# Three or four weight groups run chunk by chunk behind a norm, in the transposition banks too, and no barrier ahead of a feed-forward part

## The diff under test

`first_pair` becomes `first_groups` over a list of banks: two as before at the neighbourhood attention and at the output projection of block two, three at the head of a gated feed-forward part (acc and trp[0], with the fourth group in trp[1] right behind), four at block one's attention (acc and trp). The readers of these banks follow; for the first round of a feed-forward part they are unrolled out of the loop. `begin` ahead of a feed-forward part is gone on ScalarE and the vector engine (the one around the parameter load of a layer's first part stays).

```diff
-            def first_pair(n, rnd, gp):
+            def first_groups(n, rnd, gp, banks):
                 for j in range(2):
                     pe.wait_ge(evacuated[j], gp)
-                    pe.wait_ge(split_done, rnd * SLOTS + (j + 1))
+                pe.wait_ge(split_done, rnd * SLOTS + len(banks))
                 for k in range(NC):
                     pe.wait_ge(op_hi, n * NC + (k + 1))
                     w = slice(k * P, (k + 1) * P)
-                    for j in range(2):
-                        pe.matmul(acc[j][:, :], wH[:, j, w], opH[:, k, :], start=k == 0, stop=False)
-                        pe.matmul(acc[j][:, :], wL[:, j, w], opH[:, k, :], start=False, stop=False)
-                for j in range(2):
+                    for j, bank in enumerate(banks):
+                        pe.matmul(bank[:, :], wH[:, j, w], opH[:, k, :], start=k == 0, stop=False)
+                        pe.matmul(bank[:, :], wL[:, j, w], opH[:, k, :], start=False, stop=False)
+                for j, bank in enumerate(banks):
                     for k in range(NC):
                         pe.wait_ge(op_lo, n * NC + (k + 1))
-                        mm = pe.matmul(acc[j][:, :], wH[:, j, k * P:(k + 1) * P], opL[:, k, :],
+                        mm = pe.matmul(bank[:, :], wH[:, j, k * P:(k + 1) * P], opL[:, k, :],
                                        start=False, stop=k == NC - 1)
                     mm.then_inc(pieces_done, 1)
...
-                first_pair(layer * SPLITS1, layer * ROUNDS1, gp)
-                rest_of(pieces(("w", "g", "p0", "p1")))
+                first_groups(layer * SPLITS1, layer * ROUNDS1, gp, acc + trp)
+                rest_of(pieces(("p0", "p1")))
                 for i, name, to in ((1, "s", trp[0]), (2, "w", trp[1]), (3, "g", outp)):
-                    landed(name)
+                    landed("w")
+                    landed("g")
...
-                        first_pair(split, rounds, gps)
-                        for j in range(2, SLOTS):
-                            group(j, rounds, gps)
+                        first_groups(split, rounds, gps, acc + trp[0:1])
+                        product(SLOTS - 1, rounds, trp[1])
...
-                    copy(to, acc[m % 2][:, :], scale).then_inc(evacuated[m % 2], 1)
+                    src = trp[m % 2] if name in "wg" else acc[m % 2]
+                    copy(to, src[:, :], scale).then_inc(evacuated[m % 2], 1)
...
             def ffn(stage, rounds, count, m, at, which):
-                begin(act, stage)
+                def gate(r, j, src):
+                    settle(act, (pieces_done, r * SLOTS + rounds * SLOTS + 2 * j + 1),
+                           *[(evacuated[1], r * 2 + count)][j:])
+                    act.activation(evac[:, j, :], src[:, :], ACT.Silu).then_inc(evacuated[0], 1)
+                    act.drain().then_inc(silu_ready, 1)
                 act.preload_act_table(ACT.Silu)
-                for r_gu, n in zip(R_GU, PARTS2):
-                    with act.Fori(0, r_gu) as r:
+                for part, (r_gu, n) in enumerate(zip(R_GU, PARTS2)):
+                    if part == 0:
+                        for j, src in enumerate((acc[0], trp[0])):
+                            gate(0, j, src)
+                    with act.Fori(1 if part == 0 else 0, r_gu) as r:
                         for j in range(2):
-...
+                            gate(r, j, acc[0])
...
             def ffn(stage, rounds, silu, m, which, at, par_at=None):
-                begin(dve, stage)
+                def hidden(r, j, src):
+                    split(r + rounds, 2 * j)
+                    dve.wait_ge(silu_ready, silu + r * 2 + j + 1)
+                    dve.wait_ge(pieces_done, r * SLOTS + rounds * SLOTS + 2 * j + 2)
+                    dve.scalar_tensor_tensor(raw[:, j, :], src[:, :], 0.5, evac[:, j, :], ALU.mult,
+                                             ALU.mult).then_inc(evacuated[1], 1)
...
+                    split(r + rounds, 2 * j + 1)
                 for part, (r_gu, n) in enumerate(zip(R_GU, PARTS2)):
-                    with dve.Fori(0, r_gu) as r:
+                    if part == 0:
+                        for j, src in enumerate((acc[1], trp[1])):
+                            hidden(0, j, src)
+                    with dve.Fori(1 if part == 0 else 0, r_gu) as r:
                         for j in range(2):
...
+                            hidden(r, j, acc[1])
```

More of the change, by code:

```diff
@@ L867, in fills @@
                         yield from na_piece(layer, n)
-                first_pair(layer * SPLITS2 + SPLIT_B2, layer * ROUNDS2 + (ROUND_B2 + ROUND_NA), gp)
+                first_groups(layer * SPLITS2 + SPLIT_B2, layer * ROUNDS2 + (ROUND_B2 + ROUND_NA), gp, acc)
                 rest_of(na_piece(layer, 2))
@@ L959, in _ @@
                 neighbourhood(layer)
-                first_pair(layer * SPLITS2 + (SPLIT_B2 + 1), rounds + ROUND_OUT2, gps + GP_OUT2)
+                first_groups(layer * SPLITS2 + (SPLIT_B2 + 1), rounds + ROUND_OUT2, gps + GP_OUT2, acc)
                 for d in range(2, NC):
@@ L1305, in ffn @@
             def ffn(stage, rounds, count, m, at, which):
-                begin(act, stage)
-                act.preload_act_table(ACT.Silu)
-                for r_gu, n in zip(R_GU, PARTS2):
-                    with act.Fori(0, r_gu) as r:
+                def gate(r, j, src):
[3 more added lines that the diff above has]
+                    act.drain().then_inc(silu_ready, 1)
+                act.preload_act_table(ACT.Silu)
+                for part, (r_gu, n) in enumerate(zip(R_GU, PARTS2)):
[3 more added lines that the diff above has]
+                    with act.Fori(1 if part == 0 else 0, r_gu) as r:
                         for j in range(2):
[L1313 to L1316, removed]
+                            gate(r, j, acc[0])
                     rounds, count = rounds + r_gu + R_DOWN, count + n + NC // 2
@@ L1911, in hidden_tile @@
             def hidden_tile(a, tile):
+                if isinstance(tile, int):
+                    return a[:, tile, :]
                 return a[:, bass.ds(tile, 1), :].rearrange("p a s -> p (a s)")
@@ L1919, in ffn @@
             def ffn(stage, rounds, silu, m, which, at, par_at=None):
-                begin(dve, stage)
+                def hidden(r, j, src):
[4 more added lines that the diff above has]
+                                             ALU.mult).then_inc(evacuated[1], 1)
+                    dve.drain()
+                    tile = r * 2 + j
+                    dve.tensor_copy(hidden_tile(hidH, tile), raw[:, j, :])
+                    dve.drain()
+                    hidden_low(tile, raw[:, j, :])
+                    split(r + rounds, 2 * j + 1)
                 for part, (r_gu, n) in enumerate(zip(R_GU, PARTS2)):
-                    with dve.Fori(0, r_gu) as r:
+                    if part == 0:
+                        for j, src in enumerate((acc[1], trp[1])):
+                            hidden(0, j, src)
+                    with dve.Fori(1 if part == 0 else 0, r_gu) as r:
                         for j in range(2):
[L1924 to L1935, removed]
+                            hidden(r, j, acc[1])
                     if part < len(PARTS2) - 1:
```

## The program it belongs to

```python
for layer in range(2):                                  # block one
    h = rmsnorm(x, norm_attn[layer])
    proj = h @ w_in[layer]                              # q, k, v of four kinds of attention
    mixed = concat(stick_breaking, moba, nsa, differential)      # 4 heads of 64 each
    x = x + mixed @ w_out[layer]
    h2 = rmsnorm(x, norm_mlp[layer])
    x = x + square(relu(h2 @ w_up[layer])) @ w_down[layer]       # 4096 wide
x = rmsnorm(x, final_norm)
for l in range(2):                                      # block two, D_FF_2 = 2816
    x = layer_norm(ALPHA * x + 0.5 * swiglu(x, ffn1...), ln_g[l, 0], ln_b[l, 0])
    y = concat(pool_mixer, gated_conv_mixer, neighbourhood_attention)(x @ w_in[l])
    x = layer_norm(ALPHA * x + y @ w_out[l], ln_g[l, 1], ln_b[l, 1])
    x = layer_norm(ALPHA * x + 0.5 * swiglu(x, ffn2...), ln_g[l, 2], ln_b[l, 2])
```

## Baseline

| | |
|---|---|
| time, median of 3 | 3441.76 us (3438.66 to 3442.86) |
| profiled execution | 3449.01 us, span 3447.0 us |
| granted TensorE clock, mean | 0.973 of full speed |
| TensorE matmul (PE) busy | 3264.0 us, 95% of the span |
| weight load (PEld) | 2574.5 us, 75% |
| vector engine (DVE) | 2055.4 us, 60% |
| ScalarE (ACT) | 725.2 us, 21% |
| GpSimd (POOL) | 264.3 us, 8% |
| chain that ended last | PE 85%, DVE 5%, ACT 3% |

### Its profile

How to read it: one execution, slowest core, us unless ns; L and a number is a source line. 1 busy time by engine, 2 the same in 40 slices (tenths; PEclk the granted TensorE clock), 3 DMA queues, 4 the chain that set the end, 5 groups by cost and what they waited for, 6 DMA issues and landing times.

```text
span 3447.0 us, 45238 instructions
## 1 busy us (share of the span) xinstructions
PE 3264.0 (95%) x15126; PEld 2574.5 (75%) x15126; DVE 2055.4 (60%) x3186; ACT 725.2 (21%) x1433; POOL 264.3 (8%) x208
## 2 busy tenths in 40 slices
PE   6989999999989999999998989999899989999996
PEld 4756788878656888788886768888688867768885
DVE  4576655564775555654557775445645477764546
ACT  3465300014654000100003330000200023220002
POOL 0000100020101000200002410000000014200001
PEclk8999999999999999999999999999899999999998
DMA  4311222224112222222222213222222222222221
GB/s 177 125 38 50 72 96 98 97 86 148 38 44 65 98 98 97 91 90 95 97 86 92 68 62 99 97 98 85 81 98 95 91 93 74 71 80 98 92 91 67
DMA packets 86304, 302.79 MB, mean 88 GB/s; under 512 B 9171, under 2 KB 9939, under 8 KB 85888
## 3 DMA queue, kind: packets, MB, share of 16 engines
q1 hardware_dynamic: 78576, 282.17, 24.8%
q10 hardware_dynamic: 7568, 18.55, 1.5%
HBM read 298.56 MB, written 6.06 MB: 88 GB/s over the span
## 4 chain that ended last, share of the span: by engine, by line
PE 85%; DVE 5%; DVEq 3%; issue 3%; ACT 3%; ACTq 1%; DMA 0%; POOLq 0%; PEldq 0%; POOL 0%; SPq 0%; PEld 0%
PE acc L476 19%; PE acc L477 19%; PE acc L478 19%; PE acc L562 3%; PE acc L563 3%; PE acc L564 3%; PE acc L805 2%; PE acc L807 2%; PE acc L806 2%; PE outp L742 2%; DVE wL L1424 1%; ACT big L982 1%; PE score L703 1%; DVEq L1423 1%; PE acc L522 1%
## 5 line engine op out<-in xcount | busy, mean ns | idle before, releaser
L1424 DVE TENSOR_TENSOR wL<-wraw,wH 128x1024 fp32r<-128x1024 f32 x460 | 605.6, 1316 | 36.6 <-issue 2.9
L476 PE MATMUL acc<-opH,wH 128*128 128x512 f32 x1344 | 524.4, 390 | 7.4 <-ACT big L1315 7.4
L477 PE MATMUL acc<-opL,wH 128*128 128x512 f32 x1344 | 524.0, 390 | 0.0
L478 PE MATMUL acc<-opH,wL 128*128 128x512 f32 x1344 | 523.8, 390 | 0.0
L476 PE MATMUL acc<-hidH,wH 128*128 128x512 f32 x1072 | 417.0, 389 | 0.0
L477 PE MATMUL acc<-hidL,wH 128*128 128x512 f32 x1072 | 417.0, 389 | 0.0
L478 PE MATMUL acc<-hidH,wL 128*128 128x512 f32 x1072 | 417.0, 389 | 0.0
L1422 DVE CAST wH<-wraw 128x1024 fp32r<-128x1024 f32 x460 | 326.1, 709 | 144.7 <-PE acc L478 128.3
L1315 ACT ACTIVATE big<-acc 128x512 f32<-128x512 f32 x88 | 52.9, 601 | 1199.1 <-PE acc L478 1197.9
L476 PEld LDWEIGHTS acc<-opH,wH 128*128 128x128 f32 x1344 | 253.0, 188 | 61.2 <-issue 8.7
L478 PEld LDWEIGHTS acc<-opH,wL 128*128 128x128 f32 x1344 | 253.0, 188 | 52.7
(11 more groups left out here) (274 smaller groups left out, 4772.8 us busy)
## 6 DMA issues: line engine op xcount, KB each, us to landing
wraw<-in_weights SPq DMA_DIRECT2D x508, 512.0 KB, 3.3
wraw<-in_weights SPq DMA_DIRECT2D x32, 384.0 KB, 2.9
big<-bias_scratch ACTq DMA_DIRECT2D x10, 512.0 KB, 3.6
bias_scratch<-bias_rows ACTq DMA_DIRECT2D x3, 1280.0 KB
big<-in_par ACTq DMA_DIRECT2D x2, 1536.0 KB, 7.2
big<-in_x SPq DMA_DIRECT2D x1, 2048.0 KB, 8.7
mixT<-bias_scratch ACTq DMA_DIRECT2D x2, 1024.0 KB, 5.1
out_x<-big ACTq DMA_DIRECT2D x4, 512.0 KB, 2.6
```

Source lines behind the costliest of these rows:

```text
L476: pe.matmul(accum[:, :], wH[:, slot, w], hi[:, k, :], start=k == 0, stop=False)
L477: pe.matmul(accum[:, :], wH[:, slot, w], lo[:, k, :], start=False, stop=False)
L478: mm = pe.matmul(accum[:, :], wL[:, slot, w], hi[:, k, :], start=False, stop=k == n - 1)
L1424: dve.tensor_tensor(wL[:, slot, :], wraw[:, slot, :], wH[:, slot, :].bitcast(F32), ALU.subtract).then_inc(split_done, 1)
```

## On the chip

The edit hardly moved the run time (-0.49%).

The changed kernel takes 3424.66 us (median of 5, 3423.61 to 3429.35) against 3442.86 us (median of 5); the ratio is 0.9951 with a 95% interval of 0.9939 to 0.9963: 0.5% faster, 18.2 us by the medians. The prediction was 3427.5 us.

What follows compares the result with a forecast made beforehand. TensorE bounds the kernel (95% of the span is matmul). Silu waits of 7.4 us and inner waits of 2.85 us at three heads make 16 us, taken as 14.3: 3427.5 us, range 3422 to 3435.

Steps and rivals of the forecast that it cites:

- the first head: Second feed-forward part of layer 0: three groups together end at 2078.6 instead of 2083.2, 4.6 us less.
- the wait for Silu: TensorE waiting for the first bank at feed-forward heads: three times, 7.4 us in all, at most 3.9.
- waits for chunks and low parts inside the head: Groups outrun chunks, then meet late low parts; 2.85 us at each of three heads, removed by running three groups.
- the sum: Silu waits and inner waits at three feed-forward heads: 16 us, taken as 14.3 for later clock rises.
- The barrier: Second part of layer 0: holds ACT until 2070.29, then Silu's table loads and TensorE waits 1.75 us.
- The attention: zero: Attention starts run their first pair and go on without a gap: zero gain.
- the route to a slower kernel: First attention bank released some 7 us later, uncovered in both layers, plus bunched evacuations: 3454 us; chance of slower 0.03.

## Looking back

### Why the prediction came out right, and where its gain was too small

The main cause: TensorE, busy 95% of the span, stood still or ran slowly at the heads of three gated feed-forward parts, and the change lets it work through. From the first matmul of a head to the 97th it took 28.18, 32.38 and 28.19 us before and 23.48, 23.33 and 23.40 us after, 18.5 us together; the time fell from 3442.86 to 3424.66 us.

- **Where TensorE stands still, and the first head.** The prediction worked out one head, the second part of layer 0: eight matmuls at the low clock, then 88 that follow each other at 0.227 us, 4.6 us less than before. Measured: 4.70 us. The other second part gave 4.79.
- **Two sources.** The prediction counted the wait for Silu (7.4 us in three places) and waits for chunks and low parts inside the head (2.85 us in each). With two groups together as before, but the third and fourth in the transposition banks, the heads gained 11.1 us of the 18.5 and the kernel took 3428.7 us. The remaining 7.4 us of the heads come from running three groups together; by the times of the two kernels it is 4.0 us.
- **The step that was mis-sized: the sum.** The prediction had 16 us from the waits in the profile before and took it down to 14.3, because the waits inside a head are smaller where the clock rises later. That step was right: counted matmul by matmul against 0.227 us, the inner waits before were 2.7 us in the first of the three heads, where eight matmuls went slow, and 1.5 and 2.3 us in the others, where ten did: 6.5 us, where three times 2.85 had been counted. What the sum lacked is in the first part of layer 1: its wait of 3.9 us was charged at 3.9, but behind it the granted clock was 0.50 for 6.13 us, in which 14 matmuls issued that take 3.18 us at the full clock. Removing the wait also removed 2.95 us of slow work, and with the inner waits and a shorter slow spell at its start this head gave 9.05 us.
- **What was luck.** About 1.0 us of the 18.5 is that the slow spells at the start of the middle and last of the three heads were shorter in the changed kernel's profile. With the same groups and the barriers put back the middle head took 24.78 us instead of 23.33. That heads and time agree to 0.3 us is luck too, as executions of the changed kernel lie 5.7 us apart. The measured 3424.66 us lies inside the range of 3422 to 3435 us, on its lower side.
- **The barrier.** The prediction named it as what holds ACT ahead of Silu's table. That holds for the two second parts of the kernel before: with the barriers alone taken away the waits for Silu fell from 7.4 to 4.7 us, and the kernel took 3440.2 us, 3.2 us less and not clear of noise. The longest wait, 3.9 us at the first part of layer 1, stayed at 3.8. And with the whole change and the barriers put back the kernel took 3424.0 us: once the third and fourth group have banks of their own, a late Silu holds up nobody. Silu's table load took 1.28 us in every head. The Trainium skill, page "ScalarE: Activation LUTs", section "What ACT_TABLE_LOAD costs", gives about 1283 ns, and the trace agrees.
- **The attention: zero, as said.** The prediction gave the start of block one's attention, where four groups now run together, no gain. Four groups together do release the first bank late: its copy starts at 66.59 us instead of 58.40, of which 0.82 us is a later start of the whole stage. The low blocks are ready at 79.22 instead of 70.99, but the first product with the blocks comes at 83.94 (83.00 before), behind two more pieces and twelve transpositions, so 4.7 us of slack are left. With the attention as before the kernel took 3425.9 us. This was the route to a slower kernel, of 3454 us, that the prediction named; the delay was real and covered. Of the 3454 us, two delays of 7 us make 14; how the bunched evacuations come to the rest was not worked out.

### What to carry to other kernels

Where a bottleneck engine starts on operands that trickle in, give it more independent work per operand, in any bank that is idle at that moment; count how much work per chunk just covers the chunk's own production time (here a chunk came every 1.44 us; four matmuls of 0.227 us take 0.91, six take 1.36). A wait of the matrix engine is to be charged with the slow spell behind it, where one follows, which is read from the granted clock behind the wait. Once a buffer is free until late, the thing that used to be late (here a table load behind a barrier) needs no cure of its own.

### What the runs showed of the hardware

- Not every wait was followed by a slow spell: behind 3.92 us without a matmul the granted clock was 0.50, while behind 1.75 us at the two other heads of the kernel before the matmuls went on at their full pace. The length of a wait alone does not tell: in the changed kernel 1.98 us without a matmul, at the ReLU part of layer 0 of block one, was followed by matmuls 0.43 us apart from 393.91 to 396.89. At the low clock matmuls of 512 columns were 0.43 us apart. The Trainium skill, page "TensorE: Matmul & The Clock Gate", section "Wait — 56ns, not 53.3ns?", gives 426.7 ns for such a distance on a cold array, and the trace agrees; at the full clock it gives 215.7 ns, where 0.227 us is measured here, and the measurement decides.
- The attention stages vary by more than the change could show there. Windows of their late part, of the kernel before (two lines) and of the changed one (two lines), for layer 0 and layer 1:

```profile
220.00:403.91 183.91, 159.51 (x821) 113.25 (x822) 122.37 (x297) 97.59 (x218) 10.05 (x7) 0.92 0.15 49
...
928.50:1110.72 182.22, 156.79 (x821) 111.18 (x822) 123.44 (x299) 98.72 (x218) 10.07 (x7) 0.93 0.16 49
```

```profile
220.82:401.83 181.01, 156.79 (x821) 111.15 (x822) 122.40 (x297) 97.57 (x218) 10.04 (x7) 0.92 0.15 50
...
926.70:1111.51 184.81, 159.44 (x821) 113.14 (x822) 123.17 (x299) 98.50 (x219) 10.04 (x7) 0.92 0.15 49
```

  The same 821 matmuls are busy 2.7 us longer in one layer or in the other, so one stage came out 2.9 us shorter and the other 2.6 us longer and the two cancel. With the attention of before and only the barriers gone, the first stage took 355.21 us against 360.11, so the change isn't what moves it. What does was not tried.
